# A hybrid decoder step on one Trainium2 core: the up rows' low halves move from VectorE to GpSimd

## The chip, the core and the metric

The kernel is one program on one core of a Trainium2 chip. Its engines run their own instruction streams and meet at semaphores: TensorE (matmuls into PSUM), VectorE, ScalarE, GpSimd, and SyncE (SP), which issues most of the transfers. The metric is the device time of one execution, in microseconds (us); lower is better.

## The reference, cut to what matters

One decoder layer runs on 512 prompt tokens and 64 sample tokens, 576 in all, with D = 2048. Behind the attention stands PEER, a feed-forward layer of 16384 experts, each with an "up" row `u` and a "down" row `v`:

```python
def block(xt):                                      # 8 heads, the best 16 experts each: 128 per token
    ...
    idx = idx.reshape(TB, PEER_HEADS * K)
    u_e = u[idx]
    v_e = v[idx]
    act = jax.nn.gelu(jnp.einsum('td,ted->te', xt, u_e).astype(jnp.float32), approximate=False)
    coef = (gate * act).astype(xt.dtype)
    return jnp.einsum('te,ted->td', coef, v_e)
```

## The kernel before, in words

The stages run one after the other: a norm and transpose, the projection, attention of both groups, the merge, the experts' queries, `route` (which picks the experts), `experts`, and `finish`. The change lies in `experts`, about 2119 to 3955 us of the trace.

Float32 products are made from float32r halves: of each operand a high half `hi` (rounded by a ScalarE copy) and a low half `lo = x - hi`, and three matmuls for one, hi*hi, hi*lo and lo*hi (PASSES). So each loaded tile needs a high half and a low half before TensorE can use it.

`experts` treats the tokens in two ways. For the last 320 tokens (DENSE) it multiplies every expert: N_KEYS = 128 rows of 128 experts each. The first 256 tokens (SPARSE) get their `v` rows by indirect fetches, 128 slots for each of two tiles of 128 tokens, 8 slots (FETCH) in a block. The loop goes over BLOCKS = 32 blocks of ROWS = 4 rows. A block has four quarters q:

- TensorE: `outputs(b, q)`, 48 matmuls of `v` with the block's coefficients in four chunks, and then `dots(4b+q+5)`, 48 matmuls of an up row with the tokens. A block waits for `coef_split` (the low half of the coefficients), each `outputs` for `v_split`, each of its chunks for `added` (PSUM has been added up), and each `dots` for `u_split`.
- ScalarE: `gelu(4b+q+4)`, `v_hi(4b+q+1)`, `u_hi(4b+q+6)` (the high half of an up row, which then raises `u_rounded`), and at the block's end `coef_hi(b+1)`.
- VectorE, in this order: once in a block `coefs_of_slots(b)`; then in each quarter `weigh`, `v_lo`, two `add`, `take(b, 2q)`, two `add`, in the last quarter `coef_lo(b+1)`, then `u_lo(4b+q+6)` (line 2028), and `take(b, 2q+1)`. A `take` adds one fetched row, times its coefficient, to `total`.
- GpSimd: `turn(b)` copies the addresses of its slots, and for k = 0 to 7 issues `fetch_row(b, s, k)` (line 1939, 1 MB into one of two buffers) and `fetch_hot(s, k)` (line 1943, the activation of the next block's slot k). `fetch_row` waits for `taken`, so that the take two slots before has freed the buffer; the first `fetch_hot` waits for `coefs_of_slots` of the block.
- SP: loads `raw_u`, `raw_v` and the gates, in a fixed order. `load_u(n+2)` waits for `u_split` of row n, since the raw row's buffer is then free.

After block 15 the first tile's sums are stored, and VectorE waits for the store (line 2101), clears `total` and goes on with the second tile. `u` and `raw_u` have two buffers each, and rows 2 to 5 get their low halves ahead of the loop.

Beside the loop two more places matter for reading the rows: in `merge_heads` (line 430) and `route` (line 1607) GpSimd already makes low halves, the latter while VectorE sorts and compares (lines 1674 to 1683).

Of the kernel before, what the change touches and what calls it, by code (L numbers as in the profile page):

```python
# [5 lines left out]
ALU = mybir.AluOpType  # L6
ACT = mybir.ActivationFunctionType
AX_X = mybir.AxisListType.X
F32 = mybir.dt.float32
# [15 lines left out]
HI, LO = 0, 1  # L25
# [1816 lines left out]
ROWS = 4  # L1842
FINISH_TILES = (P, 2 * P, 3 * P, TOKENS - P, 0)
BLOCKS = N_KEYS // ROWS
# [5 lines left out]
def experts(nc, c, raw_u, u, total):  # L1850

    ctx, sb, sem = stage(nc)
    with ctx:
# [11 lines left out]
        u_rounded, u_split, v_rounded, v_split = sem("u_rounded"), sem("u_split"), sem("v_rounded"), sem("v_split")  # L1865
# [7 lines left out]
        def v_slot(part, s):  # L1873
            return c.act[part][:, 8 * s:8 * s + 8, 0:SPARSE]
# [59 lines left out]
        @block.gpsimd  # L1934
        def _(pool):
            def fetch_row(b, s, k):
                pool.wait_ge(taken, b * FETCH + (k + 1))
                pool.sem_inc(c.held, 1)
                pool.indirect_dma_start(fetched[:, k % 2, :], None, c.d.v,  # L1939
                                        bass.IndirectOffsetOnAxis(ap=at[:, s, k:k + 1], axis=0)).then_inc(fetched_here[k % 2], 16)  # L1940

            def fetch_hot(s, k):
                pool.indirect_dma_start(hot_s[:, k:k + 1], None, row_elements,  # L1943
                                        bass.IndirectOffsetOnAxis(ap=at[:, s, FETCH + k:FETCH + k + 1], axis=0)).then_inc(hot_s_here, 16)

            def turn(b, s, more):
                pool.wait_ge(coef_s_ready, b + 1)
                pool.sem_inc(c.held, 1)
                width = 2 * FETCH if more else FETCH
                pool.tensor_copy(at[:, s, 0:width].unsqueeze(1), c.table[:, bass.ds(b + 1, 1), 0:width]).then_inc(at_ready, 1)  # L1950
                pool.wait_ge(at_ready, b + 2)
                pool.sem_inc(c.held, 1)
                for k in range(FETCH):
                    fetch_row(b, s, k)
                    if more:
                        if k == 0:
                            pool.wait_ge(coef_s_ready, b + 2)
                            pool.sem_inc(c.held, 1)
                        fetch_hot(s, k)

            pool.tensor_copy(at[:, 1, FETCH:2 * FETCH], c.table[:, 0, FETCH:2 * FETCH]).then_inc(at_ready, 1)
            pool.wait_ge(at_ready, 1)
            for k in range(FETCH):
                fetch_hot(1, k)
            with pool.Fori(0, SPARSE_BLOCKS // 2) as i:
                for s in range(2):
                    turn(i * 2 + s, s, True)
            pool.wait_ge(taken, SEL + 2)
            pool.dma_start(c.d.proj[0:P, 0:D], total[:, :]).then_inc(total_stored, 16)
            with pool.Fori(SPARSE_BLOCKS // 2, BLOCKS // 2 - 1) as i:  # L1970
                for s in range(2):
                    turn(i * 2 + s, s, True)
            for s in range(2):
                turn(BLOCKS - 2 + s, s, s == 0)
            pool.wait_ge(total_stored, 16)

        @block.scalar
# [46 lines left out]
        @block.vector  # L2024
        def _(dve):
            def u_lo(n, s):
                dve.wait_ge(u_rounded, n + 1)
                dve.tensor_tensor(u[LO][s][:, :, :], raw_u[s][:, :, :], u[HI][s][:, :, :].bitcast(F32), ALU.subtract).then_inc(u_split, 1)

            def v_lo(n, s):  # L2030
                dve.wait_ge(v_rounded, n + 1)
                dve.tensor_tensor(v_slot(LO, s), raw_v[:, s].rearrange("e r (a d) -> e (r a) d", d=SPARSE),  # L2032
                                  v_slot(HI, s).bitcast(F32), ALU.subtract).then_inc(v_split, 1)

            def weigh(n, r, loads):
                dve.wait_ge(hot_ready, n + 1)
                dve.wait_ge(g_here, loads)
                x = hot[:, r, :].rearrange("p (g t) -> p g t", t=GROUP)
                dve.tensor_tensor(x, x, gates[:, :, r % 2, :], ALU.mult).then_inc(weighed, 1)

            def coef_lo(b):
                dve.wait_ge(coef_rounded, b + 1)
                dve.tensor_tensor(coef[LO][:, :, :], hot[:, :, :], coef[HI][:, :, :].bitcast(F32), ALU.subtract).then_inc(coef_split, 1)  # L2043

            def coefs_of_slots(b):
                dve.wait_ge(hot_s_here, b * (16 * FETCH) + 16 * FETCH)
                dve.wait_ge(taken, b * FETCH + 2)
                dve.sem_inc(c.held, 1)
                dve.tensor_tensor(coef_s[:, :].unsqueeze(1), hot_s[:, :].unsqueeze(1), c.gate_s[:, bass.ds(b, 1), :], ALU.mult).then_inc(coef_s_ready, 1)  # L2049
                dve.wait_ge(coef_s_ready, b + 2)  # L2050

            def take(b, k):
                dve.wait_ge(taken, b * FETCH + (k + 2))
                dve.wait_ge(fetched_here[k % 2], b * (8 * FETCH) + (16 * (k // 2) + 16))
                dve.sem_inc(c.held, 1)
                dve.scalar_tensor_tensor(out=total[:, :], in0=fetched[:, k % 2, :], scalar=coef_s[:, k:k + 1], in1=total[:, :],  # L2056
                                         op0=ALU.mult, op1=ALU.add).then_inc(taken, 1)

            def add(b, q, m):
                dve.wait_ge(mixed, b * (ROWS * CHUNKS) + (q * CHUNKS + m + 1 + CHUNKS))  # L2060
                y = c.y_t[:, q * CHUNKS + m, :]
                dve.tensor_tensor(y, y, c.bank[:, 4 + m, 0:DENSE], ALU.add).then_inc(added, 1)

            dve.sem_inc(mixed, CHUNKS)
            dve.sem_inc(added, CHUNKS)
            dve.sem_inc(taken, 2)
            dve.sem_inc(coef_s_ready, 1)
            dve.sem_inc(dotted, 2)
            dve.memset(c.y_t[:, :, :], 0.0).then_inc(cleared, 1)
            dve.memset(total[:, :], 0.0).then_inc(cleared, 1)  # L2070
            dve.sem_inc(u_split, FIRST_ROWS)
            u_lo(2, 0)
            for n in range(3):
                weigh(n, n, 16 * (n // 2) + 16)
                u_lo(n + 3, (n + 3) % 2)
            weigh(3, 3, 32)
            v_lo(0, 0)
            coef_lo(0)
            dve.wait_ge(cleared, 2)

            def turn(b, last):
                coefs_of_slots(b)
                for q in range(ROWS):
                    if last < 2:
                        weigh(b * ROWS + (q + 4), q, b * 32 + (16 * (q // 2) + 48))
                    if not (last == 2 and q == 3):
                        v_lo(b * ROWS + (q + 1), (q + 1) % 2)
                    add(b, q, 0)
                    add(b, q, 1)
                    take(b, 2 * q)  # L2090
                    add(b, q, 2)
                    add(b, q, 3)
                    if q == 3 and last < 2:
                        coef_lo(b + 1)
                    if not (last == 2 or (last == 1 and q >= 2)):
                        u_lo(b * ROWS + (q + 6), q % 2)
                    take(b, 2 * q + 1)

            with dve.Fori(0, SPARSE_BLOCKS) as b:
                turn(b, 0)  # L2100
            dve.wait_ge(total_stored, 16)
            dve.memset(total[:, :], 0.0).then_inc(cleared, 1)
            dve.wait_ge(cleared, 3)
            with dve.Fori(SPARSE_BLOCKS, BLOCKS - 2) as b:
                turn(b, 0)
            turn(BLOCKS - 2, 1)
            turn(BLOCKS - 1, 2)

# [280 lines left out]
```

## Time and profile before

| | us |
|---|---|
| median of 3 runs | 3999.44 |
| lowest, highest | 3995.05, 3999.47 |
| the profiled execution | 3998.05 |
| its span, first to last instruction | 3996.1 |

| engine | busy us | share of the span |
|---|---|---|
| TensorE matmul | 3679.9 | 92% |
| VectorE | 2435.8 | 61% |
| GpSimd | 1938.9 | 49% |
| ScalarE | 1222.5 | 31% |

The shares are means over stages with different limits. What counts here is the stage of the loop, by a view of that stretch alone, and the waits inside it. In the rows PE is TensorE's matmul, PEld its weight load, DVE VectorE, ACT ScalarE and POOL GpSimd. A timeline row is: start in us, duration in us, engine, line, operation, output<-input, shapes, count, and in brackets the idle time before it with what ended it. An instruction's duration includes the time in which it stands issued and held by something; where two rows of an engine overlap by some 0.1 us, the second began while the first was finishing.

### The profile page before, as it was taken

The page shows a single profiled execution, that of the slowest core. Times are in us where ns is not written, and L with a number is a line of the kernel's source. Part 1 is how long each engine was busy: PE and PEld are TensorE (multiplying, and loading weights), DVE is VectorE, ACT ScalarE, POOL GpSimd, SP SyncE. Part 2 cuts the span into 40 slices and gives each one's busy share as a digit, 9 for nine tenths or more (in the row PEclk, how much of TensorE's full clock was granted, in tenths as well). Part 3 has the DMA queues.
Part 4 walks back from the last instruction along what each step waited for, and adds up shares of the span by engine and source line. Part 5 has one row for each costly group of instructions (what it writes and reads, how often), then busy time and mean ns, then how long its engine had stood idle before and what let it go on. Part 6 is the DMA issues. An engine that isn't in the chain of part 4 may idle for free. (4 is left out here: it accounts for less than half of the span.)

```text
span 3996.1 us, 68032 instructions
## 1 busy us (share of the span) xinstructions
PE 3679.9 (92%) x26136; PEld 3597.9 (90%) x26136; DVE 2435.8 (61%) x3102; ACT 1222.5 (31%) x1291; POOL 1938.9 (49%) x1206
## 2 busy tenths in 40 slices
PE   6999957578969999999999999999999999999995
PEld 6999945358968999999999999999999999999995
DVE  5222146440032999444445888888887888888886
ACT  3111024311222444444443333233333233333322
POOL 1110133203433999988872554554454555554451
PEclk8999967668989999999999999999999999999997
DMA  4233011223312656555557888888888888888877
GB/s 164 105 115 111 25 63 39 54 85 123 142 51 94 204 198 210 201 204 204 206 198 285 308 304 313 305 312 309 315 308 294 310 319 308 306 313 302 321 287 247
DMA packets 256491, 855.49 MB, mean 214 GB/s; under 512 B 27104, under 2 KB 109792, under 8 KB 183106
## 3 DMA queue, kind: packets, MB, share of 16 engines
q1 hardware_dynamic: 183982, 546.08, 38.9%
q0 software_dynamic: 48928, 283.39, 18.4%
q10 hardware_dynamic: 23476, 24.61, 1.8%
q8 instruction: 67, 1.10, 0.1%
q14 instruction: 38, 0.31, 0.0%
HBM read 788.62 MB, written 65.31 MB: 214 GB/s over the span
## 5 line engine op out<-in xcount | busy, mean ns | idle before, releaser
L1939 POOL DMA_INDIRECT fetched<-in_v,at x256 | 526.6, 2057 | 653.0 <-DVE total L2056 593.5
L2124 PE MATMUL bank<-coef_hi,act_hi 128*128 128x320 f32 x2048 | 634.8, 310 | 13.0 <-DVE coef_lo L2043 8.3
L2056 DVE SCALAR_TENSOR_TENSOR total<-fetched,coef_s,total 128x2048 f32<-128x2048 f32 x256 | 600.6, 2346 | 71.8 <-issue 59.5
L2124 PE MATMUL bank<-coef_hi,act_lo 128*128 128x320 f32 x2048 | 633.1, 309 | 0.0
L2124 PE MATMUL bank<-coef_lo,act_hi 128*128 128x320 f32 x2048 | 633.1, 309 | 0.0
L1943 POOL DMA_INDIRECT hot_s<-hot_scratch,at x256 | 381.2, 1489 | 241.2 <-DVE coef_s L2049 164.3
L2124 PEld LDWEIGHTS bank<-coef_hi,act_hi 128*128 128x128 f32 x2048 | 385.3, 188 | 14.2 <-issue 5.8
L1991 ACT ACTIVATE hot<-bank 128x320 f32<-128x320 f32 x128 | 55.9, 437 | 1115.4 <-PE bank L108 1105.1
L108 PE MATMUL bank<-act_hi,first_hi 128*128 128x320 f32 (+1 forms) x1152 | 354.8, 308 | 34.7 <-DVEq L1389 30.3
L2124 PEld LDWEIGHTS bank<-coef_lo,act_hi 128*128 128x128 f32 x2048 | 385.4, 188 | 0.0
L1616 POOL TENSOR_SCALAR rt_first<-rt_number,picks_t 128x128 f32<-128x128 f32 x320 | 353.0, 1116 | 66.3 <-PE bank L1822 66.1
L2124 PEld LDWEIGHTS bank<-coef_hi,act_lo 128*128 128x128 f32 x2048 | 385.1, 188 | 0.0
L2032 DVE TENSOR_TENSOR act_lo<-raw_v,act_hi 128x2048 fp32r<-128x2048 f32 x128 | 293.3, 2292 | 132.9 <-ACT act_hi L1987 132.9
L108 PE MATMUL bank<-act_lo,first_hi 128*128 128x320 f32 (+1 forms) x1152 | 354.5, 308 | 0.0
L108 PE MATMUL bank<-act_hi,first_lo 128*128 128x320 f32 (+1 forms) x1152 | 354.2, 307 | 0.0
L108 PE MATMUL bank<-act_lo,other_hi 128*128 128x320 f32 (+1 forms) x1152 | 353.0, 306 | 0.0
L108 PE MATMUL bank<-act_hi,other_hi 128*128 128x320 f32 (+1 forms) x1152 | 352.9, 306 | 0.0
L108 PE MATMUL bank<-act_hi,other_lo 128*128 128x320 f32 (+1 forms) x1152 | 352.8, 306 | 0.0
L1807 PE MATMUL bank<-act_hi,first_hi 128*128 128x256 f32 x1024 | 290.6, 284 | 7.0 <-POOL first_lo L1607 4.6
L1807 PE MATMUL bank<-act_hi,other_hi 128*128 128x256 f32 x1024 | 287.9, 281 | 0.1
L1807 PE MATMUL bank<-act_hi,first_lo 128*128 128x256 f32 x1024 | 287.0, 280 | 0.0
L1807 PE MATMUL bank<-act_lo,first_hi 128*128 128x256 f32 x1024 | 287.0, 280 | 0.0
(407 smaller groups left out, 9595.5 us busy)
## 6 DMA issues: line engine op xcount, KB each, us to landing
raw_v<-in_v SPq DMA_DIRECT2D x128, 1024.0 KB, 7.1
first_raw<-in_u_t SPq DMA_DIRECT2D x107, 1024.0 KB, 5.0
other_raw<-in_u_t SPq DMA_DIRECT2D x106, 1024.0 KB, 5.3
rt_raw<-in_u_t SPq DMA_DIRECT2D x43, 1024.0 KB, 5.0
gates_scratch<-rt_space SPq DMA_DIRECT2D x5, 4096.0 KB, 12.2
gates<-gates_scratch SPq DMA_DIRECT2D x64, 320.0 KB, 7.6
proj_raw<-in_w_in SPq DMA_DIRECT2D x7, 2496.0 KB, 9.5
mh_raw<-in_w_out SPq DMA_DIRECT2D x16, 1024.0 KB, 4.9
```

The source lines that it names most:

```text
L108: last = pe.matmul(out, stationary(a, k), moving(b, k), start=(k == 0 and n == 0), stop=(k == KC - 1 and n == len(PASSES) - 1))
L1616: last = pool.tensor_scalar(first[:, n % 2, t, :], number[:, :], c.picks_t[:, 0, at:at + 1], c.picks_t[:, 2, at:at + 1], ALU.is_equal, ALU ...
L1807: last = pe.matmul(c.bank[:, 5 + s, 0:SPARSE], u[a][s][:, k, :], c.act[b][:, k, 0:SPARSE], start=(k == 0 and n == 0), stop=(k == KC - 1 an ...
L1939: pool.indirect_dma_start(fetched[:, k % 2, :], None, c.d.v, bass.IndirectOffsetOnAxis(ap=at[:, s, k:k + 1], axis=0)).then_inc(fetched_her ...
L1943: pool.indirect_dma_start(hot_s[:, k:k + 1], None, row_elements, bass.IndirectOffsetOnAxis(ap=at[:, s, FETCH + k:FETCH + k + 1], axis=0)). ...
L1991: act.activation(hot[:, r, :], c.bank[:, r % 2, 0:DENSE], ACT.Gelu).then_inc(hot_ready, 1)
L2032: dve.tensor_tensor(v_slot(LO, s), raw_v[:, s].rearrange("e r (a d) -> e (r a) d", d=SPARSE), v_slot(HI, s).bitcast(F32), ALU.subtract).th ...
L2056: dve.scalar_tensor_tensor(out=total[:, :], in0=fetched[:, k % 2, :], scalar=coef_s[:, k:k + 1], in1=total[:, :], op0=ALU.mult, op1=ALU.ad ...
L2124: last = pe.matmul(c.bank[:, 4 + m, 0:DENSE], v_chunk(a, q % 2, r, m), coef[z][:, r, :], start=(r == 0 and n == 0), stop=(r == ROWS - 1 an ...
```

## The change

GpSimd's `turn` gets a function `u_lo` and calls it behind the fetches of k = 1, 3, 5 and 7, for the same rows in the same order; VectorE no longer calls its own in the loop (the four ahead of the loop stay). The argument `rows` says how many of the four a block has: all four, two in the last block but one and none in the last, as before.

```diff
+            def u_lo(n, s):
+                pool.wait_ge(u_rounded, n + 1)
+                pool.tensor_tensor(u[LO][s][:, :, :], raw_u[s][:, :, :], u[HI][s][:, :, :].bitcast(F32), ALU.subtract).then_inc(u_split, 1)
+
-            def turn(b, s, more):
+            def turn(b, s, rows, more=True):
                 pool.wait_ge(coef_s_ready, b + 1)
...
                         fetch_hot(s, k)
+                    if k % 2 and k // 2 < rows:
+                        u_lo(b * ROWS + (k // 2 + 6), k // 2 % 2)
...
-                    turn(i * 2 + s, s, True)
+                    turn(i * 2 + s, s, ROWS)
...
-            for s in range(2):
-                turn(BLOCKS - 2 + s, s, s == 0)
+            turn(BLOCKS - 2, 0, 2)
+            turn(BLOCKS - 1, 1, 0, False)
...
                     if q == 3 and last < 2:
                         coef_lo(b + 1)
-                    if not (last == 2 or (last == 1 and q >= 2)):
-                        u_lo(b * ROWS + (q + 6), q % 2)
                     take(b, 2 * q + 1)
```

## Rows read from the trace of the kernel before

**Rows 1.** Busy time by stretch: a stretch inside the main loop.

```profile
core 0: us, PE busy (x) PEld busy (x) DVE busy (x) ACT busy (x) POOL busy (x), PEclk, DMA share, GB/s
2400.00:2838.00 438.00, 438.00 (x2987) 438.00 (x2987) 358.61 (x295) 135.56 (x101) 214.38 (x132) 1.00 0.84 310
```

**Rows 2.** TensorE's waits: engine, line, releaser, us in total, times, longest.

```profile
PE bank L2124 <- DVE coef_lo L2043: 8.3, 3, 3.8
...
PE bank L2124 <- DVE y_t L2062: 4.7, 2, 3.4
```

**Rows 3.** ScalarE's timeline in the loop: gelu, u_hi, the next gelu.

```profile
2810.14 0.44 ACT L1991 ACTIVATE hot<-bank 128x320 f32<-128x320 f32 x1 [10.04 <-PE bank L108]
...
2812.28 1.91 ACT L1982 ACTIVATE first_hi<-first_raw 128x2048 fp32r<-128x2048 f32 x1
2824.23 0.44 ACT L1991 ACTIVATE hot<-bank 128x320 f32<-128x320 f32 x1 [10.04 <-PE bank L108]
```

**Rows 4.** VectorE's timeline in the loop: one quarter, then single rows.

```profile
2810.70 0.49 DVE L2039 TENSOR_TENSOR hot<-hot,gates 128x320 f32<-128x320 f32 x1 [1.76 <-ACT hot L1991]
2812.41 2.29 DVE L2032 TENSOR_TENSOR act_lo<-raw_v,act_hi 128x2048 fp32r<-128x2048 f32 x1 [1.22 <-ACT act_hi L1987]
2814.62 0.88 DVE L2062 TENSOR_TENSOR y_t<-y_t,bank 128x320 f32<-128x320 f32 x2
2815.42 2.34 DVE L2056 SCALAR_TENSOR_TENSOR total<-fetched,coef_s,total 128x2048 f32<-128x2048 f32 x1
2817.68 0.88 DVE L2062 TENSOR_TENSOR y_t<-y_t,bank 128x320 f32<-128x320 f32 x2
2818.48 2.28 DVE L2028 TENSOR_TENSOR first_lo<-first_raw,first_hi 128x2048 fp32r<-128x2048 f32 x1
...
2832.58 1.49 DVE L2043 TENSOR_TENSOR coef_lo<-hot,coef_hi 128x1280 fp32r<-128x1280 f32 x1
...
2838.76 0.17 DVE L2049 TENSOR_TENSOR coef_s<-hot_s,gate_s 128x8 f32<-128x8 f32 x1 [0.23 <-DVE total L2056]
...
2850.54 2.35 DVE L2056 SCALAR_TENSOR_TENSOR total<-fetched,coef_s,total 128x2048 f32<-128x2048 f32 x1 [1.60 <-issue]
```

**Rows 5.** GpSimd's timeline in the same stretch: fetches of rows and of hot.

```profile
2818.57 3.01 POOL L1939 DMA_INDIRECT fetched<-in_v,at  x1 [6.32 <-DVE total L2056]
...
2824.14 0.94 POOL L1939 DMA_INDIRECT fetched<-in_v,at  x1 [0.30 <-issue]
2825.39 0.94 POOL L1943 DMA_INDIRECT hot_s<-hot_scratch,at  x1 [0.30 <-issue]
...
2840.98 2.71 POOL L1939 DMA_INDIRECT fetched<-in_v,at  x1 [0.30 <-issue]
```

**Rows 6.** Line 1939: duration of a fetch's issue in ns, least/median/most.

```profile
L1939 POOL DMA_INDIRECT fetched<-in_v,at x256: 932/2330/3058, 2134.7 to 3945.9; - x128
```

**Rows 7.** VectorE's timeline in the routing stage.

```profile
1608.00 2.53 DVE L1674 TENSOR_TENSOR rt_weight<-rt_best 128x128 f32<-128x128 f32 x1
1610.46 6.69 DVE L1678 TENSOR_TENSOR rt_space<-rt_rankf,rt_rank 128x2048 f32<-128x2048 f32 x2
```

**Rows 8.** GpSimd's timeline in the same stretch of the routing stage.

```profile
1607.98 2.40 POOL L1607 TENSOR_TENSOR first_lo<-rt_raw,first_hi 128x1024 fp32r<-128x1024 f32 x1 [0.69 <-ACT first_hi L1551]
1610.55 8.89 POOL L1607 TENSOR_TENSOR other_lo<-first_raw,other_hi 128x1024 fp32r<-128x1024 f32 x2 [0.16 <-ACT other_hi L1551]
```

**Rows 9.** Groups by line, GpSimd: busy us, mean ns of one, idle before.

```profile
L430 POOL TENSOR_TENSOR mh_lo<-mh_raw,mh_hi 128x2048 fp32r<-128x2048 f32 x16 | 73.3, 4582 | 42.1 <-ACT mh_hi L402 42.1
```

**Rows 10.** TensorE's timeline: the first matmul of the second block after the store.

```profile
3123.79 0.63 PE L2124 MATMUL bank<-coef_hi,act_hi 128*128 128x320 f32 x1 [3.78 <-DVE coef_lo L2043]
```

**Rows 11.** Busy time by stretch behind that gap; PEclk stands before the last two numbers.

```profile
3123.80:3125.00 1.20, 1.20 (x4) 1.20 (x5) 1.20 (x1) 1.20 (x2) 0.59 (x1) 0.50 0.42 139
...
3127.00:3128.00 1.00, 1.00 (x9) 1.00 (x8) 1.00 (x1) 0.71 (x1) 0.00 (x0) 1.00 0.97 410
```

**Rows 12.** VectorE's timeline: clearing the sums after the store.

```profile
3069.92 1.76 DVE L2102 MEMSET total<- 128x2048 f32 x1 [6.00 <-DMA proj_scratch<-total]
```

More of the change, by code:

```diff
@@ L1971, in _ @@
                 for s in range(2):
-                    turn(i * 2 + s, s, True)
-            for s in range(2):
-                turn(BLOCKS - 2 + s, s, s == 0)
+                    turn(i * 2 + s, s, ROWS)
+            turn(BLOCKS - 2, 0, 2)
+            turn(BLOCKS - 1, 1, 0, False)
             pool.wait_ge(total_stored, 16)
```

## The prediction

> **What bounds the kernel now.** I read the busy shares by stretch first. In the main loop TensorE is busy for every microsecond of 2400 to 2838 at full clock, and VectorE for 82% of it [rows 1]. The waits of TensorE name only two on VectorE in the whole stage: 8.3 us in three waits on `coef_lo` and 4.7 us in two on `add` [rows 2]. So the loop is TensorE's, and what is taken from VectorE can give back 13 us at most. ScalarE's timeline gives the beat: its gelu starts when a row's dots end, and two of them lie 14.09 us apart [rows 3]. That is a quarter of a block (one q); a block is 4 x 14.09 = 56.4 us. I count a quarter from gelu's start and a block from TensorE's start on it.
>
> VectorE's timeline of one quarter [rows 4]: weigh (0.49 us), v_lo (2.21 from start to next start), two adds (0.80), take 2q (2.26), two adds, u_lo, take 2q+1. Then it idles until the next gelu. The next timeline to read is GpSimd's, with VectorE's beside it. A fetch that meets nothing lasts 0.94 us, and the next issue begins 0.30 later [rows 5]. But the fetch at 2818.57 lasts 3.01 and ends at 2821.58, 0.82 after the end of the u_lo that ran then (2818.48 + 2.28 = 2820.76) [rows 4, 5]. The median of all 256 fetches is 2.33, the least 0.93 [rows 6]: **an indirect DMA's issue waits for a VectorE instruction with two SBUF inputs.** It doesn't hold VectorE back (takes keep their 2.34).
>
> For GpSimd tensor_tensors it holds both ways. In the routing stage VectorE's 128x128 tensor_tensor at 1608.00 lasts 2.53 us, to 0.15 after the end of GpSimd's (1607.98 + 2.40). Then two VectorE instructions last 6.69 and two of GpSimd's 8.89 from nearly the same start, where GpSimd's is 2.40 alone: they take strict turns, each held for a whole instruction of the other [rows 7, 8].
>
> **The change part by part.** 126 u_lo run before, 4 of them ahead of the loop; 122 move: four in each of blocks 0 to 29, two in block 30.
>
> *Removed from VectorE:* four u_lo of 2.21 us (the pace of v_lo, the same shape), 8.8 us per block. VectorE isn't the bound, so by itself this is worth 0 to 13 us [rows 2].
>
> *Added to GpSimd:* four tensor_tensors of 128x2048. The same shape lasts 4.58 us there in an earlier stage [rows 9], 18.3 us per block, while 14.09 - 4 x 0.94 - 4 x 0.30 leaves 9.1 us per quarter. By shares it fits. The Trainium skill ("Perfetto Trace Analysis", Optimizing Scalar/DVE Operations) warns that moving work between these two engines may not help, as they share a read port. By that sentence alone the sum is nothing gained, 3998; by the rows it is the chain that follows, which is worse than nothing.
>
> *The wait added on GpSimd* (`u_rounded`): u_hi ends at 2812.28 + 1.90, 4 us into its quarter [rows 3]; by the chain below GpSimd gets there later, so it costs nothing. Behind u_lo in GpSimd's queue stand the next two fetches and `hot` fetches, and behind those VectorE's takes.
>
> *The new chain.* A fetch waits for the take two before it (two buffers), 0.81 us after its end (2815.42 + 2.34 = 2817.76, to 2818.57) [rows 4, 5]. u_lo stands behind the fetches of its quarter and locks the next take out. From the end of one u_lo to the end of the next, in quarters 2 and 3:
> - take 2q 2.26, two adds 0.80, take 2q+1 2.26. The fetch 2q+2 comes 0.81 after take 2q ends, when take 2q+1 has just begun: in the trace of before it is 0.09 late against the u_lo in that place (2818.48, 2818.57) and is held [rows 4, 5]. So it finishes 0.82 after take 2q+1, and its hot fetch meets weigh 0.49 and v_lo 2.21 and ends 0.82 after them;
> - 0.30, fetch 2q+3 0.94, 0.30, hot fetch 0.94, u_lo 4.58. The take 2q+2 would be due about here: fetches land some 6.9 us after their issue ends (2840.98 + 2.71 = 2843.69, to the take at 2850.54, ahead of which VectorE stood idle) [rows 4, 5], and this one ended 5.5 us before u_lo begins. So u_lo gets the lock first and the take waits.
>
> Sum 2.26 + 0.80 + 2.26 + 0.49 + 2.21 + 0.82 + 0.30 + 0.94 + 0.30 + 0.94 + 4.58 = **15.9 us, against TensorE's 14.09.** In quarter 1 the first take and the adds fall ahead: 12.8. Quarter 0 counts from the end of `coef_lo`: take 7 2.26, the slots' coefficients 0.17 with a gap of 0.23 on either side, weigh 0.49, v_lo 2.21, adds 0.80, take 0 2.26 (which holds fetch 1), 0.82 + 0.30 + 0.94, u_lo 4.58: 15.3. The next block's `coef_lo` needs take 6 2.26, adds 0.80, itself 1.49 [rows 4]: 4.6. TensorE starts a block when `coef_lo` is there, so a block is 15.3 + 12.8 + 2 x 15.9 + 4.6 = 64.5 us, **8.1 more than 56.4.**
>
> *What else moves.* TensorE needs the four u_lo 21.1, 35.2, 49.3 and 63.4 us after a block's start (the beat, and half a quarter of outputs ahead of the dots, 48 matmuls of its 96); they end at 15.3, 28.1, 44.0 and 59.9. The cover is 3.5 to 7 us, so that costs nothing. SP's next load of raw_u goes out about 4.5 us later than at 2820.76, with some 15 us until its u_hi: nothing. In the gap at each block's end the clock falls. After a gap of 3.78 us it was granted at 0.50, the lower of the two levels (1.2 GHz), and at full again some 3 us later [rows 10, 11]: half of that, 1.5 us, is lost work, and it lies inside the 8.1, as TensorE waits at the block's end anyway.
>
> *Sum.* 29 blocks x 8.1 = 235. Block 0 starts on time and block 30 has half: together nothing, or up to 8 more. In the middle VectorE waits 6.0 us for the stored total and clears it for 1.76 [rows 12]; with the 0.5 behind it 8.3 us, of which 3.8 are paid now [rows 10]: 4.5 more on the new chain. 3998 (the profiled execution; its span 3996.1, 2 outside it; the median of the runs is 1.4 above) + 239.5 = **4238 us**. The bounds: where a fetch wins the race by 0.1 us (0.09 in the rows), a quarter is 14.7, since the hot fetch then waits for take 2q+1 and only the next fetch for v_lo (0.82 + 0.30 to its start, v_lo ends at 2.70, + 0.82 + 0.30 + 0.94 + 4.58, after 5.32). That takes 1.2 from two quarters, so 62.0 per block: 4166. Where u_lo in two quarters loses its turn to a landed take as well (up to 2.26 each): some 4300. I take the middle, as the race is lost in the rows of the same pair.
>
> **The rivals.**
> *Not slower: the fetches don't wait.* One mechanism decides: whether a two-input instruction holds the DMA issue. Without that hold the quarter is 2.26 + 0.80 + 2.26, 0.81, 0.94, 0.30, 0.94, 4.58 = 12.9, under 14.09; TensorE stays the bound, 3998. Decided at 14.09: 1.8 us of holds must vanish. Against it are the 3.01 and the median of 2.33 [rows 5, 6]. For it: VectorE has less to run, so issues may fall into its gaps. The Trainium skill ("SBUF — State Buffer", SBUF: two separate sides) says that a VectorE instruction with two SBUF inputs shuts GpSimd out only where GpSimd reads SBUF. By that rule, taking an issue as descriptor writing alone, this case would be the one; the 3.01 speaks against such a reading. 9%.
>
> *Faster:* neither the lock nor the fetches cost, and the 13 us of waits on VectorE go [rows 2]: 3985. It needs the turns that the two engines take [rows 7, 8] to be absent in the loop. 3%.
>
> *Much slower:* u_lo loses two turns each time, to take and v_lo: 2.26 more in each quarter, 17.1 per block, 4495. GpSimd lost one at a time there [rows 7, 8]. 4%.
>
> *The u_lo come late for TensorE itself:* 3.5 us of cover would have to go; then it waits at the dots and no longer at `coef_lo`, and the time is the same chain's.
>
> **How the numbers follow.** The chain between 4166 and 4300 has 72%, a mild form of it (the loop falls behind only in some blocks, 4010 to 4166) 12%, not slower 9%, faster 3%, much slower 4%. The range 4110 to 4310 takes in the chain with its bounds and part of the mild form. A measurement of this kernel can tell about 0.2%, 8 us: faster 0.03, same 0.09, slower 0.88.
>
> **What would show it.** In the profile after: u_lo on GpSimd at 4.6 us and longer where it waits; takes with a mean well above 2.34, as they wait inside their own duration; TensorE waiting for `coef_lo` some 29 times for 5 to 7 us, with a granted clock of 0.50 behind each; GpSimd's fetches still at 2 to 3 us; gelus 14.1 us apart inside a block, and blocks of about 64 us. The prediction is wrong if blocks stay at 56.4, if takes keep 2.34 beside a running u_lo, or if TensorE waits for u_lo.

## The result and the profile after

The changed kernel takes 4223.92 us (median of 4 runs, 4219.91 to 4229.50), the kernel before 3998.31 on the same chip (4 runs, 3995.05 to 3999.47). The ratio is 1.0569, with a 95% interval of 1.0556 to 1.0582: slower by 226 us, where 4238 was predicted, with a range of 4110 to 4310. The profiled execution of the changed kernel has a span of 4218.2 us, 222.1 more than that of before.

The page of the changed kernel, busy us by engine (share of the span, instructions), and two of its groups (busy us, mean ns of one | idle time before and what ended it):

```profile
PE 3746.0 (89%) x26136; PEld 3655.3 (87%) x26136; DVE 2591.4 (61%) x2980; ACT 1222.9 (29%) x1291; POOL 2587.3 (61%) x1328
...
L2062 DVE SCALAR_TENSOR_TENSOR total<-fetched,coef_s,total 128x2048 f32<-128x2048 f32 x256 | 1027.8, 4015 | 331.6 <-DMA fetched<-in_v,at 298.0
...
L1939 POOL DMA_INDIRECT fetched<-in_v,at x256 | 517.8, 2023 | 293.6 <-DVE total L2062 217.4
```

VectorE runs 122 instructions fewer and is busy 156 us longer: the take, 2.34 us before [rows 4], has a mean of 4.02, because it waits inside its own duration. The stretch that was TensorE's alone [rows 1] now reads, with TensorE's waits of the whole kernel below it:

```profile
2400.00:2838.00 438.00, 402.60 (x2635) 400.80 (x2634) 353.10 (x236) 118.62 (x89) 349.15 (x147) 0.95 0.77 274
```

```profile
PE bank L2128 <- DVE coef_lo L2049: 160.8, 32, 6.9
...
PE bank L2128 <- DVE y_t L2068: 10.1, 4, 3.9
```

TensorE gets 2635 matmuls done there and 2987 before. It waits 160.8 us for `coef_lo`, where it waited 8.3 [rows 2], and no wait in the loop names a low half of u. That is 152.5 us more; with 66.1 us that TensorE is busy longer with the same 26136 matmuls (3746.0 against 3679.9) and 5.4 more on `add` it makes 224, where the span has grown by 222. The 66 are work at the lower clock level, as the stretches behind a gap of 5.16 us, which ends at 2606.37, show (busy us of PE, PEld, DVE, ACT and POOL, PEclk; PEclk stands before the last two numbers):

```profile
2606.37:2607.50 1.13, 1.13 (x4) 1.13 (x5) 1.13 (x1) 1.13 (x2) 0.62 (x1) 0.50 0.00 0
...
2610.00:2612.00 2.00, 2.00 (x9) 2.00 (x9) 2.00 (x2) 0.29 (x1) 2.00 (x1) 0.53 0.35 147
2612.00:2614.00 2.00, 2.00 (x16) 2.00 (x15) 1.45 (x3) 0.00 (x0) 1.49 (x2) 1.00 0.36 55
```

The line that works once per block, the slots' coefficients, gives the pace of the whole loop. Of before, and then of after (ns least/median/most, first and last start):

```profile
L2049 DVE TENSOR_TENSOR coef_s<-hot_s,gate_s x32: 157/168/170, 2161.6 to 3912.5; 128x8 f32<-128x8 f32 x32
```

```profile
L2055 DVE TENSOR_TENSOR coef_s<-hot_s,gate_s x32: 159/167/170, 2161.3 to 4134.6; 128x8 f32<-128x8 f32 x32
```

31 blocks in 1750.9 us are 56.48 each; in 1973.3 they are 63.65. The difference over the loop is 222.4 us, so all that was lost was lost in the loop. Inside a block VectorE, and GpSimd beside it, go like this:

```profile
2922.90 1.48 DVE L2049 TENSOR_TENSOR coef_lo<-hot,coef_hi 128x1280 fp32r<-128x1280 f32 x1
...
2963.08 7.20 DVE L2062 SCALAR_TENSOR_TENSOR total<-fetched,coef_s,total 128x2048 f32<-128x2048 f32 x1 [2.11 <-DMA fetched<-in_v,at]
...
2971.00 2.34 DVE L2062 SCALAR_TENSOR_TENSOR total<-fetched,coef_s,total 128x2048 f32<-128x2048 f32 x1
2973.26 0.48 DVE L2045 TENSOR_TENSOR hot<-hot,gates 128x320 f32<-128x320 f32 x1
2973.67 2.28 DVE L2038 TENSOR_TENSOR act_lo<-raw_v,act_hi 128x2048 fp32r<-128x2048 f32 x1
...
2986.76 1.48 DVE L2049 TENSOR_TENSOR coef_lo<-hot,coef_hi 128x1280 fp32r<-128x1280 f32 x1
```

```profile
2935.37 4.62 POOL L1948 TENSOR_TENSOR first_lo<-first_raw,first_hi 128x2048 fp32r<-128x2048 f32 x1
...
2947.74 4.61 POOL L1948 TENSOR_TENSOR other_lo<-other_raw,other_hi 128x2048 fp32r<-128x2048 f32 x1
...
2963.51 4.61 POOL L1948 TENSOR_TENSOR first_lo<-first_raw,first_hi 128x2048 fp32r<-128x2048 f32 x1
2971.09 3.08 POOL L1939 DMA_INDIRECT fetched<-in_v,at  x1 [2.97 <-DVE total L2062]
2974.47 2.30 POOL L1943 DMA_INDIRECT hot_s<-hot_scratch,at  x1 [0.30 <-issue]
2977.08 0.94 POOL L1939 DMA_INDIRECT fetched<-in_v,at  x1 [0.30 <-issue]
2978.33 0.94 POOL L1943 DMA_INDIRECT hot_s<-hot_scratch,at  x1 [0.30 <-issue]
2979.29 4.59 POOL L1948 TENSOR_TENSOR other_lo<-other_raw,other_hi 128x2048 fp32r<-128x2048 f32 x1
```

Read it as one chain: u_lo ends at 2968.12; the take that it held ends 2.16 later, at 2970.28; 0.81 after that the fetch is issued, 0.09 behind the next take, and ends 0.83 after it; its hot fetch ends 0.82 after v_lo; then 0.30, 0.94, 0.30, 0.94 and u_lo again, 15.78 us after the last one began. ScalarE's gelu goes on at TensorE's own beat inside the block (2955.19, 2969.28: 14.09); the difference gathers until the next `coef_lo`.

### The profile page after: what moved, and what is told of

The parts are those of the page before. It is cut to its first block and busy times, and to the rows that moved or that the text cites. A ratio compares the mean times of both kernels' runs of the same rounds, so it can differ in the third digit from the quotient of the medians.

```text
span 4218.2 us, 68092 instructions
## 1 busy us (share of the span) xinstructions
PE 3746.0 (89%) x26136; PEld 3655.3 (87%) x26136; DVE 2591.4 (61%) x2980; ACT 1222.9 (29%) x1291; POOL 2587.3 (61%) x1328
## 5 line engine op out<-in xcount | busy, mean ns | idle before, releaser
L2062 DVE SCALAR_TENSOR_TENSOR total<-fetched,coef_s,total 128x2048 f32<-128x2048 f32 x256 | 1027.8, 4015 | 331.6 <-DMA fetched<-in_v,at 298.0
L2128 PE MATMUL bank<-coef_hi,act_hi 128*128 128x320 f32 x2048 | 665.4, 325 | 171.1 <-DVE coef_lo L2049 160.8
L1939 POOL DMA_INDIRECT fetched<-in_v,at x256 | 517.8, 2023 | 293.6 <-DVE total L2062 217.4
L2128 PE MATMUL bank<-coef_lo,act_hi 128*128 128x320 f32 x2048 | 658.5, 322 | 0.0
L2128 PE MATMUL bank<-coef_hi,act_lo 128*128 128x320 f32 x2048 | 657.0, 321 | 0.0
L2128 PEld LDWEIGHTS bank<-coef_hi,act_hi 128*128 128x128 f32 x2048 | 408.7, 200 | 180.7 <-issue 160.6
L1943 POOL DMA_INDIRECT hot_s<-hot_scratch,at x256 | 418.2, 1634 | 177.9 <-DVE coef_s L2055 103.4
L2128 PEld LDWEIGHTS bank<-coef_lo,act_hi 128*128 128x128 f32 x2048 | 409.1, 200 | 0.0
L2128 PEld LDWEIGHTS bank<-coef_hi,act_lo 128*128 128x128 f32 x2048 | 407.9, 199 | 0.0
L278 POOL DMA_DIRECT2D proj_scratch<-proj_out x70 | 38.5, 549 | 409.8 <-DVE proj_out L317 400.6
```

The lines of the kernel that those rows point to most:

```text
L278: pool.dma_start(dst[t * P:t * P + rows, bass.ds(n * cols, cols)], out[0:rows, t, :]).then_inc(stored[t], 16)
L1939: pool.indirect_dma_start(fetched[:, k % 2, :], None, c.d.v, bass.IndirectOffsetOnAxis(ap=at[:, s, k:k + 1], axis=0)).then_inc(fetched_her ...
L2128: last = pe.matmul(c.bank[:, 4 + m, 0:DENSE], v_chunk(a, q % 2, r, m), coef[z][:, r, :], start=(r == 0 and n == 0), stop=(r == ROWS - 1 an ...
```

## The experiments

All times are medians; each ratio is to the kernel before on the same chip, with its 95% interval. A block's length is worked out as above, from the first and last start of the coefficients' line over 31 blocks. Diffs are against the changed kernel, except where another is named.

| kernel | us | ratio | block, us |
|---|---|---|---|
| before | 3998.31 | 1 | 56.48 |
| the change | 4223.92 | 1.0569 [1.0556, 1.0582] | 63.65 |
| no hot fetches in the loop | 4000.99 | 1.0002 [0.9991, 1.0014] | 56.49 |
| low half ahead of the odd hot fetch | 4127.33 | 1.0322 [1.0292, 1.0352] | 60.64 |
| both hot fetches behind the low half | 4113.44 | 1.0287 [1.0257, 1.0317] | 59.97 |
| before, with an extra read on GpSimd | 4415.15 | 1.1042 [1.1010, 1.1074] | 69.71 |
| GpSimd only writes | 3995.50 | 0.9990 [0.9978, 1.0001] | 56.57 |
| one low half of four moved | 4013.74 | 1.0044 [1.0027, 1.0061] | 56.89 |
| two of four moved | 4062.89 | 1.0169 [1.0140, 1.0197] | 58.07 |
| two halves back to back | 4253.71 | 1.0646 [1.0623, 1.0670] | 64.74 |
| two halves, hot fetch between | 4154.21 | 1.0389 [1.0359, 1.0419] | 61.32 |

**Is it the chain's length?** The theory is that a loop over both engines (fetch, hot fetch, fetch, hot fetch, u_lo, held take) became longer than TensorE's quarter. The rival is that the engines' shares, or the lock by itself (GpSimd and VectorE hold each other up, each for a whole instruction), cost the time. The first kernel shortens the loop and leaves lock and low halves as they are.

```diff
                             pool.sem_inc(c.held, 1)
-                        fetch_hot(s, k)
...
-                dve.wait_ge(hot_s_here, b * (16 * FETCH) + 16 * FETCH)
+                dve.wait_ge(hot_s_here, 16 * FETCH)
```

> The changed kernel without the hot fetches of the loop (the activations of the sparse slots are left out: every block uses those of block 0). u_lo stays on GpSimd, with its reads and its place. Chain theory: a quarter loses the two hot issues and their holds; take 2.26, adds 0.80, take 2.26, fetch ends 0.82 later, 0.30, the next fetch held by v_lo to 8.84, u_lo 4.6: 13.4 us, under TensorE's 14.09, so the whole loss is gone, 3990 to 4020 us, and VectorE's takes are still held by u_lo (mean well over 2.34). Share theory (what GpSimd reads, VectorE loses, whatever the order): u_lo's holds are unchanged, 4180 to 4224.

Measured 4000.99: the chain's figure. Takes are still held, as the row of VectorE shows; GpSimd's timeline shows the loop itself:

```profile
2510.98 6.90 DVE L2061 SCALAR_TENSOR_TENSOR total<-fetched,coef_s,total 128x2048 f32<-128x2048 f32 x1
```

```profile
2511.10 4.62 POOL L1948 TENSOR_TENSOR first_lo<-first_raw,first_hi 128x2048 fp32r<-128x2048 f32 x1
2518.69 3.07 POOL L1939 DMA_INDIRECT fetched<-in_v,at  x1 [2.97 <-DVE total L2061]
...
2524.89 4.61 POOL L1948 TENSOR_TENSOR other_lo<-other_raw,other_hi 128x2048 fp32r<-128x2048 f32 x1
2532.47 3.07 POOL L1939 DMA_INDIRECT fetched<-in_v,at  x1 [2.97 <-DVE total L2061]
```

A quarter of the chain is 13.78 us (2518.69 to 2532.47), under 14.09, and a take of 6.90 us costs nothing. With the hot fetches back it is 15.78, and 226 us are lost. So neither the lock nor the u_lo cost time by themselves; the length of what is strung on them does.

The next kernel keeps every instruction and changes only the order:

```diff
-                        fetch_hot(s, k)
                     if k % 2 and k // 2 < rows:
                         u_lo(b * ROWS + (k // 2 + 6), k // 2 % 2)
+                    if more:
+                        fetch_hot(s, k)
```

> The changed kernel with u_lo one place earlier: between the odd fetch of a row and its hot fetch, and no longer behind both. The same instructions in all. Chain theory: the hot fetch falls into the time behind u_lo in which GpSimd waits for a take anyway, 1.2 us or less per quarter shorter: blocks of 60 to 62.5 us and 4110 to 4185 us in all. Share and queue theories: the same instructions, the same time, 4224.

Measured 4127.33, in the chain's range: the odd hot fetch is now issued while the held take runs. What bounds it then was asked with one more order, both hot fetches of a pair last:

```diff
-                    if more:
-                        if k == 0:
+                    if k % 2 and k // 2 < rows:
+                        u_lo(b * ROWS + (k // 2 + 6), k // 2 % 2)
+                    if more and k % 2:
+                        if k == 1:
...
+                        fetch_hot(s, k - 1)
                         fetch_hot(s, k)
-                    if k % 2 and k // 2 < rows:
-                        u_lo(b * ROWS + (k // 2 + 6), k // 2 % 2)
```

> The changed kernel with both hot fetches of a pair issued behind the low half (fetch, fetch, low half, hot, hot). If only the chain of fetch, low half and take counts: 0.8 + 3.38 + 0.94 + 4.6 + 2.16 = 11.9 us, under TensorE's 14.09, and 3995 to 4030. If GpSimd's own queue is the next bound (two of its four issues held by a take or a v_lo, some 14.4 to 15 us a quarter, as where the odd hot fetch alone stood behind): 4100 to 4180, with hardly any idle time on GpSimd. If the engines' shares alone count and the order is of no matter: the 4224 of the changed kernel.

Measured 4113.44, the figure for GpSimd's own queue as the bound. GpSimd's timeline of the kernel with only the odd hot fetch behind, and its waits in 2400 to 2838 of the one with both, show it:

```profile
2541.87 4.60 POOL L1948 TENSOR_TENSOR other_lo<-other_raw,other_hi 128x2048 fp32r<-128x2048 f32 x1
2546.63 2.83 POOL L1943 DMA_INDIRECT hot_s<-hot_scratch,at  x1 [0.16 <-issue]
2549.76 2.75 POOL L1939 DMA_INDIRECT fetched<-in_v,at  x1 [0.30 <-issue]
2552.82 2.29 POOL L1943 DMA_INDIRECT hot_s<-hot_scratch,at  x1 [0.30 <-issue]
2555.41 0.94 POOL L1939 DMA_INDIRECT fetched<-in_v,at  x1 [0.30 <-issue]
2556.37 4.61 POOL L1948 TENSOR_TENSOR first_lo<-first_raw,first_hi 128x2048 fp32r<-128x2048 f32 x1
```

```profile
POOL fetched L1939 <- issue: 16.3, 50, 1.4
...
POOL fetched L1939 <- POOL at L1954: 7.8, 8, 1.0
```

In that stretch GpSimd waits for no take any more: one instruction follows the other. But a quarter of its queue, in the kernel with the odd hot fetch behind, is 14.50 us (2541.87 to 2556.37), as three of its four issues are held to 2.3 to 2.8 us by VectorE. Each order that was tried only changes who holds whom, and none of the three comes down to 56.48.

**What is it about GpSimd's instruction?** To the kernel before, with VectorE still making the low halves, GpSimd gets a tensor_tensor of the same size in the same place, on operands that are always there, into a spare bf16 tile that nobody reads (4.62 us on the mean):

```diff
+            def extra(n):
...
+                pool.tensor_tensor(spare[:, :, :], c.act[HI][:, :, SPARSE:SPARSE + P].bitcast(F32), c.act[LO][:, :, SPARSE:SPARSE + P].bitcast(F32), ALU.subtract).then_inc(spared, 1)
...
+                    if k % 2 and k // 2 < rows:
+                        extra(b * ROWS + (k // 2 + 6))
```

> The kernel before, u_lo still on VectorE, with a tensor_tensor of the same size added on GpSimd at the places where the change has its u_lo (it reads two resident operands and writes a spare tile nobody reads). Chain theory: take 2q+1 now comes 2.2 us later, behind VectorE's own u_lo, so the quarter is some 18 us and a block 70 to 73: 4400 to 4500 us. Queue theory (only GpSimd's time counts, VectorE isn't held): as the changed kernel, 4224 or less.

Measured 4415.15: nothing depends on its output, and it costs 416 us, more than the change, since the four u_lo on VectorE stand in the chain too (a block of 69.71 against 63.65). So the loss needs no low half that comes late for TensorE or SP: the read on GpSimd alone makes it. The opposite probe, with the changed kernel's u_lo replaced by three zero fills (2048, 2048 and 1024 columns) that read nothing, so that the low halves of u are left out:

```diff
-                pool.tensor_tensor(u[LO][s][:, :, :], raw_u[s][:, :, :], u[HI][s][:, :, :].bitcast(F32), ALU.subtract).then_inc(u_split, 1)
+                pool.memset(u[LO][s][:, :, :].bitcast(F32), 0.0).then_inc(spared, 1)
...
+                pool.memset(u[LO][s][:, :, :].bitcast(F32), 0.0).then_inc(spared, 1)
...
+                pool.memset(u[LO][s][:, 0:8, :].bitcast(F32), 0.0).then_inc(u_split, 1)
```

> The changed kernel with u_lo's subtraction replaced by three zero fills of the same tile (2048, 2048 and 1024 elements; the low halves of the up rows are left out, so 122 rows count with their high half alone). GpSimd is taken for some 4 to 5 us at the same place and raises the same semaphore, but reads nothing from SBUF. Chain theory: without the hold of the takes a quarter is about 13 us; TensorE is the bound again, 3990 to 4050 us, takes at 2.34. Queue theory: the time that GpSimd's queue is taken is what counts, 4200 to 4230.

Measured 3995.50. The fills, from GpSimd's timeline, and the line of the takes:

```profile
2505.69 1.81 POOL L1950 MEMSET first_lo<- 128x2048 f32 x1 [1.54 <-ACT first_hi L1996]
2507.66 1.81 POOL L1953 MEMSET first_lo<- 128x2048 f32 x1 [0.15 <-POOL first_lo L1950]
2509.62 0.95 POOL L1956 MEMSET first_lo<- 128x1024 f32 x1 [0.15 <-POOL first_lo L1953]
```

```profile
L2070 DVE SCALAR_TENSOR_TENSOR total<-fetched,coef_s,total x256: 2337/2344/2353, 2168.3 to 3955.8; 128x2048 f32<-128x2048 f32 x128
```

GpSimd is taken for 4.88 us each time (2505.69 to 2510.57), longer than by a u_lo, and not one of 256 takes lasts more than 2.353. So GpSimd's time alone costs nothing: a subtraction that reads SBUF holds the take, and a fill that only writes doesn't. The two are different operations as well, and no run here parts that from the reading. The Trainium skill says of a VectorE instruction with two SBUF inputs ("SBUF — State Buffer", Who interferes with whom) that it contends with a GpSimd instruction that reads SBUF and not with one that only writes; the 2353 ns agree. This kernel also prices the relief of VectorE by four u_lo per block: the interval of 0.9978 to 1.0001 is -9 to 0 us.

**How many low halves does the loop bear?** One per block (k = 7), and two (k = 3 and 7); VectorE keeps the others. The edit of the first, without the semaphores that it needs:

```diff
-                    if k % 2 and k // 2 < rows:
+                    if k in (7,) and k // 2 < rows:
...
+                    if q not in (3,) and not (last == 2 or (last == 1 and q >= 2)):
+                        u_lo(b * ROWS + (q + 6), q % 2)
                     take(b, 2 * q + 1)
```

> One u_lo of four on GpSimd (the last of the block), three on VectorE as before. Chain theory: a quarter without GpSimd's u_lo has slack, so one long quarter is caught up: 0 to 1 us per block, 3995 to 4035 us. Share theory: a quarter of the loss, 56 us, 4055.

> Two u_lo of four on GpSimd (those behind the fetches 3 and 7), two on VectorE. Chain theory: every other quarter is short, partly caught up, 57 to 60 us per block, 4020 to 4110 us. Share theory: half of the loss, 112 us, 4110.

Measured 4013.74 and 4062.89 (the two runs of the second lie 17 us apart), both in the chain's ranges. Per block that is 0.4 and 1.6 us, and 7.2 with all four: not in proportion, as a chain with some slack behaves, where a price per instruction would give 1.8 and 3.6.

**Can the take get in between?** Each low half was made in two halves of 1024, in the hope that the held take gets its turn after the first:

```diff
-                pool.tensor_tensor(u[LO][s][:, :, :], raw_u[s][:, :, :], u[HI][s][:, :, :].bitcast(F32), ALU.subtract).then_inc(u_split, 1)
+                for h in range(2):
+                    at_h = slice(None), slice(8 * h, 8 * h + 8), slice(None)
+                    last = pool.tensor_tensor(u[LO][s][at_h], raw_u[s][at_h], u[HI][s][at_h].bitcast(F32), ALU.subtract)
+                last.then_inc(u_split, 1)
```

> The changed kernel with each u_lo on GpSimd as two instructions of 1024 elements, so that VectorE is held 2.3 us at a time and can get its turn between them. Chain theory: GpSimd's own path is as long (2 x 2.37 and a turn of VectorE between), the take that was held 4.6 now starts 2.3 earlier, but the second half then waits for it: blocks of 61 to 64 us, 4140 to 4225 us. Hold theory (the length of one hold is what costs): half of the loss, 4110 or less.

Measured 4253.71, outside both expectations and slower than the change. The two rows of GpSimd and VectorE that matter (the two halves share one row):

```profile
2526.45 4.75 POOL L1950 TENSOR_TENSOR first_lo<-first_raw,first_hi 128x1024 fp32r<-128x1024 f32 x2
```

```profile
2526.23 7.13 DVE L2065 SCALAR_TENSOR_TENSOR total<-fetched,coef_s,total 128x2048 f32<-128x2048 f32 x1 [2.31 <-DMA fetched<-in_v,at]
```

The take ends at 2533.36, 2.16 after the second half's end: it did not get in, and in none of the 122 pairs of this trace did one. The halves cost 4.75 where one piece costs 4.61, which makes 0.6 of the 1.1 us per block; the rest wasn't traced. Whether the length or the closeness of the two is to blame was asked by putting the odd hot fetch between them:

```diff
+                    if h == 0:
+                        between()
...
-                        fetch_hot(s, k)
+                    hot = lambda: more and fetch_hot(s, k)
                     if k % 2 and k // 2 < rows:
-                        u_lo(b * ROWS + (k // 2 + 6), k // 2 % 2)
+                        u_lo(b * ROWS + (k // 2 + 6), k // 2 % 2, hot)
+                    else:
+                        hot()
```

> The changed kernel with each low half made in two halves of 1024 and the pair's odd hot fetch issued between them. Chain theory, with the lock given over wherever something else than a second tensor_tensor follows on GpSimd: the held take ends some 2.2 us after the first half, so the chain of a quarter is 0.8 + 3.38 + 2.6 + 0.94 + 2.4 + 2.16 = 12.3 us; GpSimd's own queue is then the longer one, 3.38 + 2.6 + 0.94 + 2.4 + 0.16 + 2.83 + 2.4 = 14.7 us against TensorE's 14.09, and the time 4020 to 4130. If GpSimd keeps VectorE out until both halves are done whatever stands between, the take still ends 2.2 us after the second half, a quarter is 16 us or more, and the time 4220 to 4290.

Measured 4154.21, 24 above the first range and well under the second. The mechanism is the first theory's:

```profile
2558.42 2.42 POOL L1950 TENSOR_TENSOR other_lo<-other_raw,other_hi 128x1024 fp32r<-128x1024 f32 x1
2561.00 2.83 POOL L1943 DMA_INDIRECT hot_s<-hot_scratch,at  x1 [0.16 <-issue]
2563.85 2.40 POOL L1950 TENSOR_TENSOR other_lo<-other_raw,other_hi 128x1024 fp32r<-128x1024 f32 x1
```

```profile
2559.32 3.69 DVE L2069 SCALAR_TENSOR_TENSOR total<-fetched,coef_s,total 128x2048 f32<-128x2048 f32 x1 [2.17 <-DMA fetched<-in_v,at]
```

The first half ends at 2560.84 and the take 2.17 later, at 2563.01; the hot fetch is held for it, and the second half comes after. GpSimd's queue is the bound again (in 2400 to 2838 it is busy for 404 of 438 us and waits for no take), which is why the time doesn't fall to 3998. In this kernel the lock is handed over where the hot fetch stands between the halves (all 118 takes that waited got in), and in the one before it never was. That the halves follow at once doesn't explain this alone, as the part on the turns below shows.

## Why the prediction was right, point by point

**The bound and the relief.** TensorE was the bound of the loop, and the relief of VectorE was put at 0 to 13 us; the zero fills, with GpSimd taken as long, show 0 to 9.

**The fetch's hold.** It stands as read: 0.83 after the take, 0.82 after v_lo. The rival in which fetches don't wait is refuted by the fetches of 3.08 and hot fetches of 2.30 in the chain, whose holder is a VectorE instruction with two inputs. The sentence of the Trainium skill weighed with it ("SBUF — State Buffer", SBUF: two separate sides) tells of GpSimd instructions that read; the 3.08 shows that issues are held as well. An issue's row names `at`, its addresses in SBUF, as an input, so the rows don't tell whether it is held as one that reads.

**The race.** The fetch was to lose by 0.09 us against take 2q+1; it is issued at 2971.09, the take begins at 2971.00. A tenth of a microsecond was read from another pair in the trace of before, and it held at both places of 29 of the 30 full blocks.

**The chain's sum.** In the block shown, u_lo ends 15.6 us after `coef_lo`, the next 12.4, 15.8 and 15.8 after one another, and `coef_lo` 4.4 after the last: 63.9, where 15.3, 12.8, 15.9, 15.9 and 4.6 had been summed to 64.5. u_lo itself is 4.61 (4.58 predicted). The blocks of the trace come in threes: the coefficients' line starts at 3377.82, 3442.36, 3506.22 and 3568.86, which is 64.5, 63.9 and 62.6 apart, where before has 56.35. So the sum was met in every third block, and an ordinary block pays 7.4 on the mean (without the first, the last and four around the middle), not 8.1; TensorE's waits of 5 us and more came in 22 blocks, where 29 had been forecast. 29 x 7.36 = 213, and the 222 of the loop leave 9: 6.6 in the first block, 0.9 in the last and 1.5 in the middle, where up to 8 had been allowed for the first and last and 4.5 for the middle. The errors have opposite signs, and 17 us are left of the 239.5 in the loop, 14 by the medians. What sets the round of three was not asked.

**What was to cost nothing** cost nothing: in the loop TensorE waits for no low half of u.

**The landing: a step that failed without harm.** A fetch was taken to land 6.9 us after its issue ends, so that u_lo begins before the take is due, 5.5 us after the issue (the chain's own terms, 2.70 + 0.30 + 0.94 + 0.30 + 0.94, give 5.2). The row that it came from ends in "issue" [rows 4], but its wait was the transfer's: in the trace of before the last completion of that fetch is recorded at 2850.42, 0.12 ahead of the take and 6.7 after the issue. What failed is that this time was carried over to the changed kernel. There the fetch issued until 2974.17 lets its take begin at 2979.03:

```profile
2979.03 7.01 DVE L2062 SCALAR_TENSOR_TENSOR total<-fetched,coef_s,total 128x2048 f32<-128x2048 f32 x1 [2.29 <-DMA fetched<-in_v,at]
```

That is 4.9 us. By the completions recorded in blocks 1 to 29, the fetches of k = 4 and 6 land 6.8 and 6.7 us after their issue before the change and 4.6 and 4.9 after it (medians); why they land sooner was not asked. The take begins 0.26 before the record of u_lo (2979.29). By the turns as the prediction told them it should have gone first, with u_lo held by up to 2.26, its case for 4300. It was held all the same, as takes are that begin so shortly ahead (last section). The outcome was right, and this part of its reason was not. In the one full block where u_lo did lose its turn, this didn't cost what that case says:

```profile
3027.42 6.08 POOL L1948 TENSOR_TENSOR first_lo<-first_raw,first_hi 128x2048 fp32r<-128x2048 f32 x1
```

That quarter took 18.1 us, but in the next one the fetch was issued 0.09 ahead of the take and not behind it, and it took 11.9; the block was 61.5, shorter than the others.

**The turns** [rows 7, 8] were told too broadly. In the routing stage VectorE got in between GpSimd's two halves of 1024 that follow one another at once, which is why the two last 8.89 us; in the kernel with two halves back to back it never did. In the routing stage's program each half stands behind a wait of its own, while one wait stands ahead of both halves of a u_lo, and VectorE's instruction is another; what decides was not tested. For one u_lo at a time the price of one turn each was right; the case of 4495 didn't occur.

**The clock.** Its fall behind the gap was foreseen with full clock 3 us later and 1.5 us of work lost. Behind the gap of 5.16 us that ends at 2606.37 it lasts 5.6 us, to 2612, which is 2.8 us lost; over the loop it is the 66 us above, some 2.2 per block. Its place was right: it is paid inside the blocks' 7.4, as the chain sets the block's end, and adds nothing to the sum.

## What to carry to other kernels

When work moves to an engine that has room by its share, write out the closed loop that it joins (who waits for whom, once around, with the holds inside the durations) and compare that with the bound's beat: here GpSimd had room for four u_lo, and the loop was 1.7 us longer than a quarter. A stall is not a loss by itself, as takes held for 6.9 us cost nothing where the loop was 13.78. A landing time read in one kernel need not hold in the next: the same fetches landed 2 us sooner after the change.

## What the runs showed of the hardware that was not expected

**A take that begins shortly ahead of a GpSimd tensor_tensor's record is held by it.** In the kernel with two low halves moved, each u_lo follows a hot fetch's issue at once, and takes land around its start. VectorE's and GpSimd's rows of two such meetings:

```profile
2654.95 7.43 DVE L2065 SCALAR_TENSOR_TENSOR total<-fetched,coef_s,total 128x2048 f32<-128x2048 f32 x1 [0.63 <-DMA fetched<-in_v,at]
...
3002.59 2.35 DVE L2065 SCALAR_TENSOR_TENSOR total<-fetched,coef_s,total 128x2048 f32<-128x2048 f32 x1 [0.57 <-DMA fetched<-in_v,at]
```

```profile
2655.62 4.60 POOL L1951 TENSOR_TENSOR other_lo<-other_raw,other_hi 128x2048 fp32r<-128x2048 f32 x1
...
3003.31 6.10 POOL L1951 TENSOR_TENSOR other_lo<-other_raw,other_hi 128x2048 fp32r<-128x2048 f32 x1
```

A take that begins 0.67 us before u_lo's record is held for all of it; one that begins 0.72 before goes first, and u_lo lasts 6.10. In this kernel, the changed one and the one with two halves back to back, every take between 0 and 0.67 us ahead was held and every one from 0.72 on went first. The Trainium skill ("Perfetto Trace Analysis", GPSIMD Engine Instruction) says that the record of a GpSimd instruction that reads a tensor begins with its first read, after it has begun to execute; the rows agree with a lock taken before the record begins. A take that asks for the lock only some time after its own record begins would look the same, and why it is 0.7 us no run here tells. It doesn't explain why no take gets in between two halves: in the routing stage the records follow as closely, and VectorE gets in.

**Behind a gap of 3.53 us the clock fell only after TensorE had started again.** TensorE's rows at the start of two blocks of the changed kernel, and two stretches behind the first:

```profile
2668.98 0.41 PE L2128 MATMUL bank<-coef_hi,act_hi 128*128 128x320 f32 x1 [3.53 <-DVE coef_lo L2049]
...
2733.51 0.63 PE L2128 MATMUL bank<-coef_hi,act_hi 128*128 128x320 f32 x1 [6.39 <-DVE coef_lo L2049]
```

```profile
2668.98:2670.00 1.02, 1.02 (x7) 1.02 (x8) 1.02 (x1) 1.02 (x2) 0.61 (x1) 0.96 0.00 0
2670.00:2672.00 2.00, 2.00 (x9) 2.00 (x9) 1.55 (x3) 2.00 (x2) 0.00 (x0) 0.50 0.83 221
```

After 6.39 us without work the first matmul already takes 0.63 us, at 1.2 GHz; after 3.53 us it takes 0.41, the granted clock is 0.96 for another microsecond, and only then 0.50, with TensorE busy throughout. In the trace of before the clock was 0.50 at once behind a gap of 3.78 us [rows 10, 11], so the length of the gap is not shown to decide it alone.
